# Columns of zeros multiplied ahead of known waits of TensorE in a two-layer diffusion trunk on eight cores

## The chip, the cores and the metric

The kernel runs on the 8 cores of one Trainium2 chip. Each core works on its own share of the tokens and none waits for another. The metric is the device time in microseconds of the slowest core. Cores 0 to 3 sit on one die, 4 to 7 on the other.

## What is computed

Two transformer layers with shared weights are run over prompt tokens (32 sequences of 256) and over latent tokens (2 sequences of 1024). Width 1024. Cut to what matters:

```python
def trunk_layer(x, cond, layer, common, mix, ctx_kv):
    sh1, sc1, g1, sh2, sc2, g2 = split(silu(cond) @ mod_w + mod_b)
    h = rms_norm(x, norm_g[0]) * (1 + sc1) + sh1
    mixed = mixer_conv_diff(h) if layer % 2 == 0 else mixer_window_gqa(h)
    x = x + g1 * rms_norm(mixed, norm_g[1])
    h = rms_norm(x, norm_g[2]) * (1 + sc2) + sh2
    gate, up = split(h @ w_gu)
    x = x + g2 * rms_norm((silu(gate) * up) @ w_down, norm_g[3])

def mixer_conv_diff(h):          # layer 0
    u, q, k, v = h @ w_in
    z = a * sigmoid(gt)          # a, gt = split(u); 512 channels
    conv_out = silu(layer_norm(depthwise_conv(z, width 31) + conv_b))
    o = softmax(q0 k0) v - lam * softmax(q1 k1) v    # 4 heads of 2 x 64
    return concat(conv_out, rms_norm(o)) @ w_out

def mixer_window_gqa(h):         # layer 1: 16 query heads, 4 key heads of 64
    # prompt: full attention; latent: a band of 128 to each side plus 256 cached keys,
    # a learned sink logit in each head's softmax
    return softmax(q k) v @ w_out
```

## The kernel before

Activations lie with channels on the 128 partitions, 8 tiles deep, and tokens along the free side. A core has three groups of tokens: g = 0 and 1 are its prompt tokens (512 each), g = 2 a window of 512 latent tokens, of which 256 are its own at the end (so layer 1's output part works on 256 columns for g = 2). Weights stream into a ring in SBUF by DMA.

The order on each engine is written out by hand. `pe_program`, `act_program`, `dve_program` are three lists with the same structure; an instruction waits for the numbered event of another engine. Side work is put between main work as generators, of which `pull(filler, n)` takes the next n steps. So the order never changes at run time, and a late event holds up all that is behind it on that engine.

The eight PSUM banks are given out by `bank(key, pool)`: it takes the next bank of its pool and, if that bank's last content hasn't been read yet, makes TensorE wait for the read. This wait stands ahead of whatever is written next.

What the change touches:

- `sum_part` multiplies a tile of ones (`ones_t`) with the squares of channel tile c, which ScalarE makes (L952), and adds it into one bank: after c = 7 the bank holds the sum that an RMS norm needs. Squares of a norm ahead of a sub-layer wait for VectorE's addition to the residual (L1399 and L1401). `norms` does this in steps 3 to 10 of its 22 for the norm `pre`.
- `ln_sums` does the same for the layer norm behind the convolution: four sums of copies, then four of squares, into a bank each (L439; ScalarE's squares are L1027).
- `p0_scores(i)` computes the scores of layer 0's prompt attention (L583) in banks 0 and 1, a sub-head each; i = 0 to 15 counts head and sequence.
- `p0_conv(i)` is the convolution: for channel tile c and tap group gi = i mod 4, seven or eight taps as matmuls with diagonal tiles that VectorE writes, for g = 0 into bank 2 and for g = 1 into bank 3 (L595). A new channel tile begins at i = 4, 8 and 12 and waits until ScalarE has copied the old one out of the bank (L1019).
- `turned` turns a finished head and writes it to bank 6 (L429); ScalarE reads it back at L1010.
- `out_s1(i)` multiplies the exponentials of latent head i in layer 1 with the values (L865). Two heads share bank 3, which VectorE reads (`heads_out`, L1487); only even i takes the bank anew. In `attn_s1` the loop of 16 heads pulls one step of the prompt's output projection (`out_b`, L464), two of the norm `na` and, from head 11 on, one of the norm `nb`. Scores of the next head are L850.

## Time and profile before

| | us |
|---|---|
| median of two timed runs | 1428.31 (1409.66 and 1446.95) |
| profiled execution, its own time | 1407.2 |
| span of its slowest core (core 6) | 1405.6 |
| spans of the eight cores | 1400.5 to 1405.6 |
| TensorE busy (matmuls) | 1231.9, 88% |
| ScalarE busy | 623.0, 44% |
| VectorE busy | 528.8, 38% |

The profiled execution took 1.6 us more than the span of its slowest core, from its first to its last instruction. A busy matmul in the profile is longer than the time after which the next one starts, because they overlap; so lengths of a row of matmuls are better taken from start to start. The granted clock of TensorE is given as a share of full speed: 1.00 is 2.4 GHz and 0.50 is 1.2 GHz, and a value between is a mean over the stretch.

### The profile page before, as it was taken

The page shows a single profiled execution, that of the slowest core. Times are in us where ns is not written, and L with a number is a line of the kernel's source. Part 1 is how long each engine was busy: PE and PEld are TensorE (multiplying, and loading weights), DVE is VectorE, ACT ScalarE, POOL GpSimd, SP SyncE. Part 2 cuts the span into 40 slices and gives each one's busy share as a digit, 9 for nine tenths or more (in the row PEclk, how much of TensorE's full clock was granted, in tenths as well). Part 3 has the DMA queues.
Part 4 walks back from the last instruction along what each step waited for, and adds up shares of the span by engine and source line. Part 5 has one row for each costly group of instructions (what it writes and reads, how often), then busy time and mean ns, then how long its engine had stood idle before and what let it go on. Part 6 is the DMA issues. An engine that isn't in the chain of part 4 may idle for free.

```text
span 1405.6 us, 20813 instructions; the slowest of 8 cores (1400.5 to 1405.6 us)
## 1 busy us (share of the span) xinstructions
PE 1231.9 (88%) x7322; PEld 604.7 (43%) x7322; DVE 528.8 (38%) x1079; ACT 623.0 (44%) x1178; POOL 93.5 (7%) x178
## 2 busy tenths in 40 slices
PE   2599998888889899999899999968787899999995
PEld 1234444343444344444344454434445355555543
DVE  1222465650753433111155202355656422012238
ACT  2254575446675554221146438647476431221122
POOL 1000001000000000000101101101000000000000
PEclk9989998999889899999999999979987999999998
DMA  9829857364767363433447749535402153334313
GB/s 173 166 45 210 196 91 127 45 104 64 120 104 114 55 103 64 81 60 61 69 82 120 121 102 165 101 76 90 75 1 42 20 86 63 55 57 75 57 32 135
DMA packets 38004, 126.60 MB, mean 90 GB/s; under 512 B 7696, under 2 KB 10896, under 8 KB 31376
## 3 DMA queue, kind: packets, MB, share of 16 engines
q0 software_dynamic: 27104, 103.43, 45.6%
q1 hardware_dynamic: 10800, 21.85, 5.2%
q8 instruction: 61, 1.00, 0.3%
q14 instruction: 39, 0.32, 0.1%
HBM read 217.16 MB, written 11.53 MB: 163 GB/s over the span
## 4 chain that ended last, share of the span: by engine, by line
PE 77%; DVE 6%; ACT 6%; DMA 6%; issue 5%; DVEq 0%; ACTq 0%; SPq 0%; POOLq 0%
PE ps L397 37%; PE ps L501 14%; PE ps L464 5%; PE ps L595 4%; PE ps L403 3%; PE ps L392 2%; PE ps L692 2%; DMA s_x<-xp 2%; DVE s_tdve L1399 2%; DMA s_ring<-modw 2%; PE ps L680 1%; PE ps L711 1%; ACT s_sqr L952 1%; PE ps L412 1%; DVE s_x L1401 1%
## 5 line engine op out<-in xcount | busy, mean ns | idle before, releaser
L397 PE MATMUL ps<-s_h,s_ring 128*128 128x512 bf16 (+1 forms) x2736 | 572.1, 368 | 18.1 <-ACT s_h L970 7.1
L397 PEld LDWEIGHTS ps<-s_h,s_ring 128*128 128x128 bf16 x2736 | 268.2, 99 | 304.9 <-issue 41.1
L1556 DVE TENSOR_TENSOR s_r<-s_tact,ps 128x512 bf16<-128x512 f32 (+1 forms) x114 | 72.4, 636 | 373.3 <-PE ps L397 340.9
L501 PE MATMUL ps<-s_r,s_ring 128*128 128x512 bf16 (+1 forms) x912 | 187.3, 361 | 4.8 <-DMA s_ring<-w_down 4.2
L1088 ACT ACTIVATE s_tact<-ps 128x512 f32<-128x512 f32 (+1 forms) x132 | 73.8, 560 | 242.6 <-PE ps L397 240.9
L974 ACT ACTIVATE s_m<-ps 128x512 f32<-128x512 f32 (+2 forms) x128 | 70.5, 551 | 158.8 <-PE ps L501 74.5
L501 PEld LDWEIGHTS ps<-s_r,s_ring 128*128 128x128 bf16 x912 | 89.1, 98 | 95.1 <-issue 8.8
L392 PE MATMUL ps<-s_sqr,s_ones 128*128 128x512 bf16 (+1 forms) x200 | 73.4, 398 | 42.6 <-ACT s_sqr L952 41.6
L952 ACT ACTIVATE s_sqr<-s_m 128x512 bf16<-128x512 f32 (+1 forms) x104 | 60.5, 592 | 72.2 <-DVE s_m L1564 65.0
L464 PE MATMUL ps<-s_h,s_ring 128*128 128x512 bf16 (+1 forms) x384 | 88.7, 380 | 2.5 <-ACT s_m L974 1.5
L992 ACT ACTIVATE s_m<-ps 128x512 bf16<-128x512 f32 x112 | 64.2, 595 | 49.9 <-PE ps L680 39.1
L1399 DVE SCALAR_TENSOR_TENSOR s_tdve<-s_m,s_mpar,s_rstd 128x512 f32<-128x512 f32 (+1 forms) x96 | 67.3, 701 | 37.6 <-ACT s_rstd L963 37.5
L952 ACT ACTIVATE s_sqr<-s_x 128x512 bf16<-128x512 f32 (+1 forms) x96 | 55.9, 604 | 53.3 <-DVE s_x L1401 29.7
L992 ACT ACTIVATE s_r<-ps 128x512 bf16<-128x512 f32 (+1 forms) x112 | 58.6, 565 | 27.0 <-PE ps L806 22.2
L595 PE MATMUL ps<-s_r,s_diag 128*128 128x512 bf16 x248 | 64.1, 416 | 5.7 <-ACT s_m L1019 5.7
L1894 POOL DMA_DIRECT2D s_ring<-w_gu x66 | 34.9, 530 | 494.9 <-PE ps L397 234.0
L1391 DVE SCALAR_TENSOR_TENSOR s_tdve<-s_x,s_mpar,s_rstd 128x512 f32<-128x512 f32 (+1 forms) x88 | 60.2, 722 | 17.3 <-ACT s_rstd L963 9.4
L1401 DVE TENSOR_TENSOR s_x<-s_x,s_tdve 128x512 f32<-128x512 f32 (+1 forms) x96 | 62.2, 648 | 10.4 <-DVE s_tdve L1399 0.5
L970 ACT ACTIVATE s_h<-s_tdve,s_mpar 128x512 bf16<-128x512 f32 (+1 forms) x88 | 59.6, 697 | 8.1 <-DVE s_tdve L1391 7.8
L464 PEld LDWEIGHTS ps<-s_h,s_ring 128*128 128x128 bf16 x384 | 37.8, 102 | 45.3 <-issue 12.0
L412 PE MATMUL ps<-s_sc,s_ring 128*128 128x2 bf16 x768 | 23.0, 164 | 38.0 <-ACT s_sc L1119 16.2
L1564 DVE TENSOR_TENSOR s_m<-s_m,ps 128x512 f32<-128x512 f32 (+1 forms) x48 | 30.8, 642 | 63.5 <-PE ps L501 61.2
(125 smaller groups left out, 1073.4 us busy)
## 6 DMA issues: line engine op xcount, KB each, us to landing
s_ring<-w_gu POOLq DMA_DIRECT2D x66, 512.0 KB, 6.4
s_ring<-modw POOLq DMA_DIRECT2D x24, 1024.0 KB, 11.1
s_ring<-w_down POOLq DMA_DIRECT2D x48, 352.0 KB, 5.6
s_ring<-w_in POOLq DMA_DIRECT2D x10, 1024.0 KB, 11.9
s_ring<-w_out POOLq DMA_DIRECT2D x8, 1024.0 KB, 10.2
s_x<-xp SPq DMA_DIRECT2D x2, 2048.0 KB, 26.4
s_ring<-w_q POOLq DMA_DIRECT2D x4, 1024.0 KB, 9.6
yT<-s_x SPq DMA_DIRECT2D x16, 256.0 KB, 2.0
```

The lines of the kernel that those rows point to most:

```text
L392: e.matmul(bk[:, 0:W], ones_t[:, :], SQ[(key, "sq", c)][:, 0:W], start=c == 0, stop=c == 7).then_inc(*PE_DONE.mark(*ev))
L397: m = e.matmul(out, wv[:, k, c0:c0 + 128], h[:, k, s0:s0 + W], start=k == 0, stop=k == 7)
L464: m = e.matmul(bk[:, 0:W], wv[:, k, (c % 4) * 128:(c % 4 + 1) * 128], hT[:, g, k, 0:W], start=k == 0, stop=k == 7)
L501: m = e.matmul(bk[:, 0:W], wv[:, j, :], hid(l, j, g, W), start=j == 0, stop=j == JH - 1)
L595: m = e.matmul(bk, dg[:, j - j0, :], zP[g][:, c, :, j:j + 256], start=j == 0, stop=j == 30)
L952: e.activation(out=buf[:, 0:W], in_=src, func=AF.Square, bias=0.0, scale=1.0).then_inc(*ACT_DONE.mark((key, "sq", c)))
L974: e.activation(out=out, in_=src, func=AF.Copy, bias=0.0, scale=1.0).then_inc(*ACT_DONE.mark(*marks, ("free", ev)))
L992: e.activation(out=p[:, 0:W], in_=PS[key][:, 0:W], func=AF.Exp, bias=0.0, scale=0.125).then_inc(*ACT_DONE.mark(pkey, ("free", key)))
L1088: e.activation(out=t[:, 0:W], in_=PS[key][:, 0:W], func=AF.Silu, bias=0.0, scale=1.0).then_inc(*ACT_DONE.mark(key + ("silu",), ("free", key)))
L1399: e.scalar_tensor_tensor(t[:, 0:W], M[:, g, c, 0:W], par(l, 2 if kind == "m" else 5, c, g), RS[(key, "rstd")][:, 0:W], ALU.mult, ALU.mult) ...
L1401: e.tensor_tensor(xT[:, g, c, x0:x0 + W], xT[:, g, c, x0:x0 + W], t[:, 0:W], ALU.add).then_inc(*DVE_DONE.mark(("x", key, c), ("free", (key ...
L1556: e.tensor_tensor(hid(l, j, g, W), TA[ks][:, 0:W], PS[ku][:, 0:W], ALU.mult).then_inc(*DVE_DONE.mark(("hid", l, g, j), ("free", ku), ("fre ...
```

## The change

A new tile `zero_t` of 128 x 2 holds zeros; VectorE fills it with one memset ahead of the ones. `hold(bk, n, W, first)` issues n matmuls of the ones with column 0 of that tile, repeated W times, into the bank that the next real matmul will write. With `first` they start the sum anew each time, without it they add zero to it; the real matmuls then give the same values as before. The numbers are written in by hand, place by place: 188 matmuls of 512 columns in all.

| place | matmuls of zeros |
|---|---|
| first scores of layer 0's prompt attention | 5 and 5 |
| convolution, new channel tile, before the first bank (into bank 6) | 8, three times |
| sums of the convolution's layer norm, three groups | 4 and 8 each |
| norms at layer 0's end, g = 0 and 1, before their first sum | 6 and 6 |
| latent norm at layer 1's start, before each of 8 sums | 4 each |
| prompt norms of layer 1, g = 0: every other sum; g = 1: each | 4 x 4; 5 and 7 x 3 |
| outputs of the latent attention, every even head | 4, eight times |

```diff
+    zero_t = sb("zero", [128, 2], BF16)
...
-        def sum_part(key, c, W, pool):
+        def hold(bk, n, W, first):
+
+            for _ in range(n):
+                e.matmul(bk[:, 0:W], ones_t[:, :], zero_t[:, 0:1].broadcast_to([128, W]), start=first, stop=first)
+
+        def sum_part(key, c, W, pool, held=0):
 
             bk = bank((key, "sum"), pool) if c == 0 else PS[(key, "sum")]
+            hold(bk, held, W, c == 0)
             w.wait_ge(*ready((key, "sq", c)))
...
                 bk = bank((what, g, "sum"), pool)
+                hold(bk, 4 if what == "lnx" else 8, 512, True)
...
-        def norms(post, pre, g, W, pool):
+        def norms(post, pre, g, W, pool, held):
             for u in range(NORM_UNITS):
                 if 3 <= u <= 10:
-                    sum_part(pre, u - 3, W, pool)
+                    sum_part(pre, u - 3, W, pool, held[u - 3])
...
                 bs = bank(("S", 0, i, j), (j,))
+                hold(bs, 5 if i == 0 else 0, 512, True)
...
             for g in range(2):
+                if gi == 0 and c > 0 and g == 0:
+                    bn = bank(("none", c), (6,))
+                    hold(bn, 7, 512, True)
+                    e.matmul(bn[:, 0:512], ones_t[:, :], zero_t[:, 0:1].broadcast_to([128, 512]), start=True, stop=True).then_inc(*PE_DONE.mark(("free", ("none", c))))
                 bk = bank(("conv", g, c), (2 + g,)) if gi == 0 else PS[("conv", g, c)]
...
-        na = norms(("f", 0, 0), ("a", 1, 0), 0, 512, (6,))
-        nb = norms(("f", 0, 1), ("a", 1, 1), 1, 512, (6,))
+        na = norms(("f", 0, 0), ("a", 1, 0), 0, 512, (6,), [6] + [0] * 7)
+        nb = norms(("f", 0, 1), ("a", 1, 1), 1, 512, (6,), [6] + [0] * 7)
...
             bo = bank(ok, (3,)) if hp == 0 else PS[ok]
+            hold(bo, 4 if hp == 0 else 0, 512, True)
             w.wait_ge(*ready(("vones1", 2)))
...
-        ns = norms(("f", 0, 2), ("a", 1, 2), 2, 512, (6,))
+        ns = norms(("f", 0, 2), ("a", 1, 2), 2, 512, (6,), [4] * 8)
...
-        na = norms(("m", 1, 0), ("b", 1, 0), 0, 512, (6,))
-        nb = norms(("m", 1, 1), ("b", 1, 1), 1, 512, (6,))
+        na = norms(("m", 1, 0), ("b", 1, 0), 0, 512, (6,), [4, 0] * 4)
+        nb = norms(("m", 1, 1), ("b", 1, 1), 1, 512, (6,), [5] + [3] * 7)
...
+        e.memset(zero_t[:, :], 0.0).then_inc(*DVE_DONE.mark())
         e.memset(ones_t[:, :], 1.0).then_inc(*DVE_DONE.mark("ones"))
```

The other calls of `norms` pass eight zeros. Line numbers behind the first edit move by 7 and more.

TensorE at the convolution's first new channel tile (i = 4): scores, taps, sums of squares, a turned head, outputs. Before:

```order
27 L583 MATMUL ps<-s_r 128x256 x4
28 L595 MATMUL ps<-s_r,s_diag 128x512 x16
29 L392 MATMUL ps<-s_sqr,s_ones 128x512 x2
30 L429 MATMUL ps<-s_identb,s_ob 128x128 x2
31 L610 MATMUL ps<-s_r,s_m 128x129 x8
```

The same place after:

```order
30 L592 MATMUL ps<-s_r 128x256 x4
31 L391 MATMUL ps<-s_zero,s_ones 128x512 x7
32 L604 MATMUL ps<-s_zero,s_ones 128x512
33 L608 MATMUL ps<-s_r,s_diag 128x512 x16
34 L399 MATMUL ps<-s_sqr,s_ones 128x512 x2
```

Eight matmuls of zeros stand between the scores and the taps, ahead of the taps' wait for bank 2; they wait for bank 6.

TensorE in the latent attention of layer 1, heads 0 to 2, before (L865 outputs, L850 scores, L464 projection, L392 sums):

```order
724 L865 MATMUL ps<-s_m,s_r 128x65 x10
725 L850 MATMUL ps<-s_m 128x128
726 L850 MATMUL ps<-s_m 128x256 x2
727 L850 MATMUL ps<-s_m 128x128
728 L850 MATMUL ps<-s_m 128x256 x2
729 L464 MATMUL ps<-s_h,s_ring 128x512 x8
730 L392 MATMUL ps<-s_sqr,s_ones 128x512 x2
731 L865 MATMUL ps<-s_m,s_r 128x65 x10
```

The same place after (L879 outputs, L863 scores, L472 projection, L399 sums):

```order
753 L391 MATMUL ps<-s_zero,s_ones 128x512 x4
754 L879 MATMUL ps<-s_m,s_r 128x65 x10
755 L863 MATMUL ps<-s_m 128x128
756 L863 MATMUL ps<-s_m 128x256 x2
757 L863 MATMUL ps<-s_m 128x128
758 L863 MATMUL ps<-s_m 128x256 x2
759 L472 MATMUL ps<-s_h,s_ring 128x512 x8
760 L391 MATMUL ps<-s_zero,s_ones 128x512 x4
761 L399 MATMUL ps<-s_sqr,s_ones 128x512 x2
762 L879 MATMUL ps<-s_m,s_r 128x65 x10
```

Four zeros stand before the first head's outputs, behind the wait for their bank, and four before the first of the two sums. Nothing else moved.

## Rows read from the trace of the kernel before

**Rows 1.** The page: its first line, TensorE's busy time, the granted clock in 40 slices.

```profile
span 1405.6 us, 20813 instructions; the slowest of 8 cores (1400.5 to 1405.6 us)
...
PE 1231.9 (88%) x7322; PEld 604.7 (43%) x7322; DVE 528.8 (38%) x1079; ACT 623.0 (44%) x1178; POOL 93.5 (7%) x178
...
PEclk9989998999889899999999999979987999999998
```

**Rows 2.** Waits of TensorE: total us, times, longest us.

```profile
PE ps L392 <- ACT s_sqr L952: 41.6, 31, 5.3
...
PE ps L865 <- DVE s_ob L1487: 3.9, 3, 1.9
```

**Rows 3.** Busy time in stretches; PE, PEld, DVE, ACT, POOL, then granted clock, DMA.

```profile
163.00:168.30 5.30, 5.30 (x17) 2.06 (x18) 0.79 (x2) 1.41 (x7) 0.00 (x0) 0.68 1.04 233
188.10:193.20 5.10, 5.10 (x18) 2.00 (x19) 2.89 (x5) 3.66 (x11) 0.00 (x0) 0.73 0.97 140
212.50:218.90 6.40, 6.40 (x20) 2.31 (x20) 2.83 (x4) 2.56 (x9) 0.00 (x0) 0.55 0.97 151
921.00:937.00 16.00, 8.37 (x57) 4.54 (x57) 14.00 (x31) 8.37 (x15) 0.00 (x0) 0.62 0.52 103
...
1052.00:1072.00 20.00, 13.10 (x113) 8.15 (x112) 15.54 (x41) 13.43 (x27) 0.00 (x0) 0.50 0.00 1
```

**Rows 4.** Timeline of TensorE, two stretches: start, length, what, count, idle before.

```profile
252.46 1.89 PE L397 MATMUL ps<-s_h,s_ring 128*128 128x512 bf16 x8
254.19 0.38 PE L420 MATMUL ps<-s_m,s_permb 128*128 128x512 bf16 x1
...
1020.34 3.56 PE L464 MATMUL ps<-s_h,s_ring 128*128 128x512 bf16 x8
1023.73 0.60 PE L392 MATMUL ps<-s_sqr,s_ones 128*128 128x512 bf16 x2
```

**Rows 5.** Timeline at the convolution's first new channel tile, and a later group.

```profile
160.41 0.47 ACT L1010 ACTIVATE s_h<-ps,s_lamw 128x256 bf16<-128x256 f32 x1 [1.76 <-PE ps L429]
...
162.99 5.31 PE L595 MATMUL ps<-s_r,s_diag 128*128 128x512 bf16 x16 [1.90 <-ACT s_m L1019]
...
175.38 3.64 PE L595 MATMUL ps<-s_r,s_diag 128*128 128x512 bf16 x16
```

**Rows 6.** Timeline of TensorE at the first scores.

```profile
135.38 0.40 PE L583 MATMUL ps<-s_r 64*128 64x256 bf16 x4 [0.94 <-ACT s_m L974]
137.87 0.86 PE L583 MATMUL ps<-s_r 64*128 64x256 bf16 x4 [2.09 <-ACT s_m L992]
138.67 5.32 PE L595 MATMUL ps<-s_r,s_diag 128*128 128x512 bf16 x16
```

**Rows 7.** Timeline of TensorE, the convolution norm's sums, second and third place.

```profile
262.46 4.01 PE L439 MATMUL ps<-s_sqr,s_ones 128*128 128x512 bf16 x8 [4.01 <-ACT s_sqr L1027]
...
471.83 4.22 PE L439 MATMUL ps<-s_sqr,s_ones 128*128 128x512 bf16 x8 [3.31 <-ACT s_sqr L1027]
```

**Rows 8.** Timeline of TensorE, the norms at layer 0's end.

```profile
722.10 0.59 PE L392 MATMUL ps<-s_sqr,s_ones 128*128 128x512 bf16 x2
...
760.84 0.55 PE L392 MATMUL ps<-s_sqr,s_ones 128*128 128x512 bf16 x1 [2.55 <-ACT s_sqr L952]
761.18 3.45 PE L397 MATMUL ps<-s_h,s_ring 128*128 128x512 bf16 x8
```

**Rows 9.** Timeline of TensorE behind the latent norm's last sum.

```profile
942.40 3.30 PE L464 MATMUL ps<-s_h,s_ring 128*128 128x512 bf16 x8
```

**Rows 10.** Timeline of TensorE, the latent attention of layer 1 and its projection.

```profile
1019.09 0.38 PE L392 MATMUL ps<-s_sqr,s_ones 128*128 128x512 bf16 x1 [1.66 <-ACT s_sqr L952]
...
1056.74 0.71 PE L865 MATMUL ps<-s_m,s_r 128*128 128x65 bf16 x10 [1.93 <-DVE s_ob L1487]
...
1077.36 1.03 PE L464 MATMUL ps<-s_h,s_ring 128*128 128x256 bf16 x8
...
1078.56 1.04 PE L464 MATMUL ps<-s_h,s_ring 128*128 128x256 bf16 x8
```

More of the change, by code:

```diff
@@ L716, in pe_program @@
         taps = s0_taps()
-        na = norms(("m", 0, 0), ("b", 0, 0), 0, 512, (7,))
-        nb = norms(("m", 0, 1), ("b", 0, 1), 1, 512, (7,))
+        na = norms(("m", 0, 0), ("b", 0, 0), 0, 512, (7,), [0] * 8)
+        nb = norms(("m", 0, 1), ("b", 0, 1), 1, 512, (7,), [0] * 8)
         pull(na, 1)
@@ L740, in pe_program @@
         out_s = mixed_out(0, 2, (0, 1, 2, 3, 4, 5), (7,))
-        ns = norms(("m", 0, 2), ("b", 0, 2), 2, 512, (6,))
+        ns = norms(("m", 0, 2), ("b", 0, 2), 2, 512, (6,), [0] * 8)
         for j in range(2):
@@ L899, in pe_program @@
                 pull(ps, 1 if i % 3 else 0)
-        ns = norms(("m", 1, 2), ("b", 1, 2), 2, 256, (6,))
+        ns = norms(("m", 1, 2), ("b", 1, 2), 2, 256, (6,), [0] * 8)
         pull(ps, 14)
```

## The prediction

> **What bounds the kernel now.** I read the head of the page first: TensorE is busy for 1231.9 of 1405.6 us, so the end is set by its own row of work plus what it waits for; the strip of clock digits shows that it is at the full 2.4 GHz almost everywhere, with dips [rows 1]. Then the list of waits: TensorE's longest total is for the squares that ScalarE makes for the norms (41.6 us in 31 waits), and three waits of 3.9 us in all are for a bank that VectorE has to empty in the latent attention [rows 2]. Last, the granted clock around those waits: behind a 1.90 us wait of the convolution (seen in [rows 5]) the next 5.3 us ran at a mean clock of 0.68, and the same in 212.5 to 218.9 (0.55), in 921 to 937 (0.62), and for all of 1052 to 1072 (0.50) [rows 3]. So a wait costs twice: itself, and a stretch at 1.2 GHz behind it. Only the second part can be won by filling it. Outside the added places nothing of the order changes.
>
> **The price of one added matmul.** Eight matmuls of 128x512 start 254.19 - 252.46 = 1.73 us before their follower, 0.216 us each, at the full clock; in the slow stretch from 1020.34 the eight and their follower give (1023.73 - 1020.34) / 8 = 0.424 us [rows 4]. The added ones have the same shape and one unchanged weight tile. 188 are added: 40.6 us at the full clock, 80 us at the half, if none of it were covered. The Trainium skill ("TensorE: Matmul & The Clock Gate", Back-to-back issue gap) gives about 131 ns per matmul at 512 columns in a real stream; the whole addition would then be 24.6 us, and each exposed term below 0.6 of what I put. The trace shows 216 ns here, and that is what I use.
>
> Two things decide each place: whether the matmuls end before what TensorE waited for arrives, and whether the wait stands behind them at all. A wait for the bank stands ahead of them, so it cannot cover them.
>
> **Convolution, three places of 8 (1.73 us each).** The wait before the 16 tap matmuls is 1.90 us for the old bank's copy by ScalarE. The bank that the zeros write (bank 6) is let go by the copy of 0.47 us that starts at 160.41, before TensorE stops [rows 5]. 1.73 fits into 1.90: no cost. The gain is the slow stretch. From 162.99 the 16 take 5.31 us; at full clock, from 175.38, the same 16 take 3.64 [rows 5]. So 1.7 us there. The third place's stretch, 6.40 us busy [rows 3], holds 20 matmuls, the 16 and four small ones: 2.8 less the same way; for the second, whose clock is the least low of the three (0.73), I take 1.3. Sum **-5.8 us**; bounds -5.8 and 0.
>
> **First scores, twice 5.** TensorE waits 0.94 us here, but ScalarE's copy out of bank 0 ends that wait, which is the bank's: the first five follow it. ScalarE's exponential of the first scores, with its table load, is then late by 1.08, and the second scores at 137.87, which wait for it, too. The second five lie beside the table load. Against +1.1 stands the first convolution group: it takes 5.32 us from 138.67, against 3.64 at full clock [rows 5, 6]: -1.7. Sum **-0.6 us** (bounds -1.7 and +1.1).
>
> **Sums of the convolution's norm, 4 and 8, three times.** These eight real matmuls are paced by ScalarE's squares, 4.01 us for eight where 1.73 would do. The 4 lie inside the wait before them. The 8 then stand in the middle of the pacing: 1.73 us of zeros, after which four sums run back to back (0.86) instead of 0.5 apart. In the first place I get 0.35 us later. In the second the wait is 4.01 us, the 4 fill 0.86 of it, and the clock should still fall; the 8 then begin slow at 0.424, and I take +1.5. In the third the wait is 3.31 and the four fill its head; if the clock holds, what follows wins 0.9, and if not, the eight lose 2 [rows 7]. Sum **+2.5 us** (bounds +1 and +5).
>
> **Norms of layer 0's end, 6 and 6.** The two sums that start at 722.10 have no idle time in front [rows 8]: six zeros stand on the path, +1.3. At 760.84 the wait is 2.55 us and takes the six whole, and the eight behind it, 3.45 us, become 1.89 as in [rows 4] if the clock holds: about -1.5 with the smaller bound -1.35. Sum **-0.1 us** (bounds -0.5 and +1.3).
>
> **Layer 1's latent norm under attention, eight times 4.** From 921 to 937 VectorE is busy for 14.0 of 16 us and TensorE for 8.4 [rows 3]; what TensorE waits for is ScalarE's square, and that waits for VectorE's sum. So seven of the eight cost nothing and the faster clock gives nothing either. The eighth stands right ahead of the eight matmuls at 942.40, which waited for nothing and are slow (3.30 us) [rows 9]. It costs 0.86 to 1.7, and a clock that holds gives back up to 1.5. I take **+0.5 us** (bounds -1.5 and +1.7).
>
> **Latent attention of layer 1.** (a) The zeros in front of an even sum of the prompt's norm lie ahead of the 1.66 us wait for the odd one at 1019.09: covered, and they should keep the slow stretch of eight matmuls at 1020.34 away: 3.39 - 1.73 = 1.66; the next turn of the loop has the same pair, so **-3.3** for both [rows 4, 10]. (b) The zeros before the outputs of heads 0, 2, 4, 6 stand after no wait, and everything behind, the scores, the exponentials, the output projection, moves with them: 4 x 0.86 = **+3.4**. (c) At heads 8 to 14 three waits, 3.9 us in all and the longest 1.93, are for the bank and so are ahead of the zeros [rows 2, 10]. There TensorE is slow throughout [rows 3]. 16 zeros before outputs and 8 before two sums make 24 x 0.216 = 5 us, and the small matmuls at full clock give about that back: 13.1 us of busy time in the 20 are at 0.50, half of it beside ScalarE and VectorE. I take **0** (bounds -5 and +5). (d) In the output projection of the latent tokens, eight groups of 256 columns, the path is 1078.56 - 1077.36 = 1.20 us a group [rows 10], with six times three zeros, 0.65 each, of which ScalarE's pace covers 0.2 to 0.3: **+2.5** (bounds +1 and +4). Sum **+2.6 us**.
>
> **Sum.** -5.8 - 0.6 + 2.5 - 0.1 + 0.5 + 2.6 = -0.9 us. The profiled execution took 1407.2 us beside its span of 1405.6; that makes **1406.3, say 1406 us**. The two timed runs lie at 1409.66 and 1446.95; the profiled one belongs to the lower, and their median of 1428.31 is the middle of a wide pair, not a level. I hold the forecast against the lower one. A change under 2% of this kernel, 28 us, is about what a measurement can't tell from none.
>
> **Rivals.**
> First, the zeros leave the clock where it is. The array sees a column of zeros again and again, and no row of this trace shows such a matmul, so whether the gate takes it as work is open. For it: all that is known is waits and real work. Against it: the sums with an unchanging tile of ones run at full clock like the rest [rows 8]. Then -5.8, -1.7, -1.5, -3.3 are lost (12.3), and the zeros of (c) and (d) and of the norm's sums cost 0.424 instead of 0.216 (24, 18 and 8 of them, 50 x 0.21), some 10 us more: 1406 + 12 + 10 = **1428 us**, slower, though within 2%. It decides from the first convolution place on: if that stretch stays under full clock, this is the case. The same page of the Trainium skill says of transposes that they do not count as busy for the gate (Part 4: PE-mode transpose), and sets the gate by how busy the array was (Part 1); by the first the kinds of work differ, by the second zeros count. No row here can show either for zeros.
>
> Second, the latent attention does not give back what it is given: in (c) the clock stays at 1.2 GHz or the chain through VectorE's bank takes each four zeros at full length, +5 to +8, and (d) comes at its +4. That ends at **1416 us**, slower. It decides at 1050 us.
>
> Third, the stretch from 1052 to 1072 and the projection behind it turn fast and the short waits shrink with them: -5 in (c), -1.5 at 942, +1 in (d), sums of norm at +1: 1406 - 5 - 2 - 1.5 - 1.5 = **1396 us**, faster. VectorE's 15.5 busy us in those 20 [rows 3] speak against it.
>
> **How the numbers follow.** Forecast 0.65, first rival 0.13, second 0.14, third 0.08. The range takes in all but the outermost parts of these: 1396 to 1428. Faster by over 2% would need 1379, which no case reaches: 0.02 for what I have not seen. Slower by over 2% needs 1436: only the first rival with every bound at its far end, 0.04. Within 2%: 0.94.
>
> **What would show it.** The convolution's three groups at 3.5 us with full clock, and no idle row in front but the zeros; the second scores 1.1 us later; the sums of the convolution's norm some 0.4 to 2 us longer; one idle-free sum at 722 with six zeros before it; the stretch of 921 to 937 as long as before, at a higher clock; 1050 to 1084 about as long as before. I am wrong if the clock dips stand where they stood, or if any place with a bank's wait ahead hides its zeros.

## The result, and the profile after the change

The changed kernel takes **1416.2 us** in the median of 13 runs against 1409.96 us for the kernel before in 12 runs: a ratio of 1.0039, 95% interval 1.0029 to 1.0049. It is slower by 0.4%, a small loss, but a real one. The forecast was 1406 us, about 4 us faster than the lower of the runs it was held against; the time fell on the second rival's figure. Single runs of both kernels lie up to 11% higher, in a disturbed state of the chip; the ratio leaves them out.

The head of the page after, with its clock digits, answers to [rows 1]:

```profile
span 1413.9 us, 21074 instructions; the slowest of 8 cores (1403.5 to 1413.9 us)
...
PE 1248.4 (88%) x7388; PEld 618.6 (44%) x7510; DVE 528.9 (37%) x1080; ACT 622.9 (44%) x1178; POOL 93.5 (7%) x178
...
PEclk9789999999888999999999999999898999999998
```

TensorE has the 188 further matmuls (its weight loads number 7510 instead of 7322; 122 matmul records are missing on this core), and the mean granted clock of the cores rose from 0.930 to 0.942 before to 0.951 to 0.961. So the change does what it says: the clock is higher, and the kernel is not faster. The slowest core here is core 2. The rows that follow are of core 6, which is the core of the rows ahead of the prediction, and whose records are complete. A dip, below, is a stretch of some us at half clock.

Stretches of core 6, busy time of PE, PEld, DVE, ACT, POOL, then granted clock, DMA share and GB/s. They answer to [rows 3]:

```profile
145.00:225.00 80.00, 77.33 (x678) 40.55 (x677) 53.05 (x136) 56.19 (x163) 3.70 (x7) 1.00 0.71 133
921.00:937.00 16.00, 11.28 (x81) 5.15 (x79) 13.59 (x31) 6.50 (x12) 0.00 (x0) 0.93 0.28 65
1052.00:1072.00 20.00, 13.87 (x123) 8.12 (x124) 14.48 (x38) 10.42 (x22) 0.00 (x0) 0.84 0.01 1
```

All 80 us of the convolution are at full clock. The latent attention is at 0.84 where it was at 0.50, and still got longer.

Waits of TensorE on core 6: total us, times, longest us. They answer to [rows 2]:

```profile
PE ps L399 <- ACT s_sqr L966: 31.9, 26, 5.3
PE ps L391 <- DVE s_ob L1501: 3.4, 3, 1.9
```

The wait for ScalarE's squares fell from 41.6 to 31.9 us, filled with zeros. The wait for VectorE's bank is still there, 3.4 us instead of 3.9, and it is now line 391, the zeros themselves, that waits.

**Where the time went.** ScalarE runs the same 1178 instructions in both kernels. So I took the start of the same ScalarE instruction in both traces as a milestone, on each of the eight cores, and compared the length of each stage between two milestones. Stages are named by core 6's times in the kernel before; the numbers are means over eight cores, in us.

| stage | what is added there | forecast | measured |
|---|---|---|---|
| 100 to 145 | first scores | -0.6 | -0.86 |
| 145 to 225 | convolution | -5.8 | -5.86 |
| 225 to 268, 467 to 546 | convolution's norm sums | +2.5 | +4.2 |
| 700 to 766 | norms at layer 0's end | -0.1 | +0.2 |
| 920 to 949 | latent norm under attention | +0.5 | +0.59 |
| 949 to 1050 | latent attention, (a) and (b) | +0.1 | +0.13 |
| 1050 to 1084 | latent attention, (c) and (d) | +2.5 | +5.66 |

The stages of the table add up to +4.1. The rest, where nothing is added, sums to +0.5: +0.5 in 289 to 467, +1.4 in 546 to 700, +0.2 in 766 to 821, -1.3 in 1107 to 1138, -0.7 in the start and +0.3 in the last 25 us, which every kernel with zeros shows. Together that is the +4.6 by which the mean of the spans went from 1403.7 to 1408.3 us. The slowest core lost 8.3 us between these two executions, 1405.6 to 1413.9, since the cores of the one lie 5.1 us apart and those of the other 10.4. That is no effect of the change: the kernel before was timed again beside the experiments, and in 44 of those executions its cores lie 5.8 to 13.9 us apart, while those of the changed kernel lie 6.9 to 13.3 apart. The medians are 6.2 us apart.

### The profile page after: what moved, and what is told of

The parts are those of the page before. It is cut to its first block, busy times and chain, and to the rows that moved or that the text cites. A ratio compares the mean times of both kernels' runs of the same rounds, so it can differ in the third digit from the quotient of the medians.

```text
span 1413.9 us, 21074 instructions; the slowest of 8 cores (1403.5 to 1413.9 us)
## 1 busy us (share of the span) xinstructions
PE 1248.4 (88%) x7388; PEld 618.6 (44%) x7510; DVE 528.9 (37%) x1080; ACT 622.9 (44%) x1178; POOL 93.5 (7%) x178
## 4 chain that ended last, share of the span: by engine, by line
PE 77%; DVE 6%; ACT 6%; DMA 6%; issue 5%; DVEq 0%; ACTq 0%; SPq 0%; POOLq 0%
PE ps L404 37%; PE ps L509 14%; PE ps L472 6%; PE ps L608 4%; PE ps L410 3%; PE ps L399 2%; PE ps L705 2%; DMA s_x<-xp 2%; PE ps L391 2%; DMA s_ring<-modw 2%; DVE s_tdve L1413 2%; PE ps L693 1%; PE ps L724 1%; PE ps L419 1%; DVE s_x L1415 1%
## 5 line engine op out<-in xcount | busy, mean ns | idle before, releaser
L404 PE MATMUL ps<-s_h,s_ring 128*128 128x512 bf16 (+1 forms) x2677 | 566.4, 368 | 21.9 <-ACT s_h L984 6.6
L509 PEld LDWEIGHTS ps<-s_r,s_ring 128*128 128x128 bf16 x912 | 89.3, 99 | 95.8 <-issue 10.2
L399 PE MATMUL ps<-s_sqr,s_ones 128*128 128x512 bf16 (+1 forms) x188 | 67.9, 384 | 34.8 <-ACT s_sqr L966 33.9
L472 PE MATMUL ps<-s_h,s_ring 128*128 128x512 bf16 (+1 forms) x374 | 84.1, 369 | 3.4 <-ACT s_m L988 1.5
L608 PE MATMUL ps<-s_r,s_diag 128*128 128x512 bf16 x248 | 56.5, 379 | 0.2
L472 PEld LDWEIGHTS ps<-s_h,s_ring 128*128 128x128 bf16 x384 | 37.1, 100 | 44.1 <-issue 9.1
```

The lines of the kernel that those rows point to most:

```text
L399: e.matmul(bk[:, 0:W], ones_t[:, :], SQ[(key, "sq", c)][:, 0:W], start=c == 0, stop=c == 7).then_inc(*PE_DONE.mark(*ev))
L404: m = e.matmul(out, wv[:, k, c0:c0 + 128], h[:, k, s0:s0 + W], start=k == 0, stop=k == 7)
L472: m = e.matmul(bk[:, 0:W], wv[:, k, (c % 4) * 128:(c % 4 + 1) * 128], hT[:, g, k, 0:W], start=k == 0, stop=k == 7)
L509: m = e.matmul(bk[:, 0:W], wv[:, j, :], hid(l, j, g, W), start=j == 0, stop=j == JH - 1)
L608: m = e.matmul(bk, dg[:, j - j0, :], zP[g][:, c, :, j:j + 256], start=j == 0, stop=j == 30)
```

## The rows behind the table

TensorE's timeline in the convolution (answers to [rows 5]) and at the first scores (to [rows 6]): start, length, what, count, idle before in brackets.

```profile
135.52 1.25 PE L391 MATMUL ps<-s_zero,s_ones 128*128 128x512 bf16 x5 [0.84 <-ACT s_m L988]
...
140.00 3.64 PE L608 MATMUL ps<-s_r,s_diag 128*128 128x512 bf16 x16
...
160.68 1.69 PE L391 MATMUL ps<-s_zero,s_ones 128*128 128x512 bf16 x7
162.21 0.38 PE L604 MATMUL ps<-s_zero,s_ones 128*128 128x512 bf16 x1
162.64 3.63 PE L608 MATMUL ps<-s_r,s_diag 128*128 128x512 bf16 x16
```

Of the 1.90 us of idle time 0.05 are left, and the 16 tap matmuls take 3.63 us instead of 5.31. The first five zeros stand behind the bank's wait and cost 1.08; the other five stand in a wait, and the first taps are at full clock (3.64 instead of 5.32).

The sums of the convolution's norm, second and third place (answers to [rows 7]):

```profile
256.78 2.14 PE L447 MATMUL ps<-s_sqr,s_ones 128*128 128x512 bf16 x4 [2.53 <-ACT s_sqr L1041]
258.72 3.62 PE L391 MATMUL ps<-s_zero,s_ones 128*128 128x512 bf16 x8
262.13 1.36 PE L447 MATMUL ps<-s_sqr,s_ones 128*128 128x512 bf16 x4
...
470.82 3.41 PE L391 MATMUL ps<-s_zero,s_ones 128*128 128x512 bf16 x8
474.02 1.23 PE L447 MATMUL ps<-s_sqr,s_ones 128*128 128x512 bf16 x4
```

The four zeros ahead of the first operand leave 2.53 us of idle time, the clock falls, and the eight in the middle run at half clock: (262.13 - 258.72) / 8 = 0.426 us each. The Trainium skill ("TensorE: Matmul & The Clock Gate", "Wait — 56ns, not 53.3ns?") has 426.7 ns for 512 columns at 1.2 GHz and 215.7 at 2.4. These rows agree with it, as do the 0.424 and 0.216 us of [rows 4]. The 131 ns that the prediction took from another section of the same page is seen in none of them.

The norms at layer 0's end (answers to [rows 8]):

```profile
719.49 1.47 PE L391 MATMUL ps<-s_zero,s_ones 128*128 128x512 bf16 x6
...
758.29 1.47 PE L391 MATMUL ps<-s_zero,s_ones 128*128 128x512 bf16 x6
761.00 0.38 PE L399 MATMUL ps<-s_sqr,s_ones 128*128 128x512 bf16 x1 [1.24 <-ACT s_sqr L966]
761.22 1.89 PE L404 MATMUL ps<-s_h,s_ring 128*128 128x512 bf16 x8
```

Six zeros at 719 have no idle time in front and are paid for; six at 758 shorten a wait of 2.55 us to 1.24, and the eight matmuls behind take 1.89 instead of 3.45 us.

The latent norm's last sum under attention (answers to [rows 9]):

```profile
938.10 1.89 PE L391 MATMUL ps<-s_zero,s_ones 128*128 128x512 bf16 x4
...
940.21 2.81 PE L472 MATMUL ps<-s_h,s_ring 128*128 128x512 bf16 x8
```

The last four zeros run at half clock here, and the eight matmuls behind them take 2.81 us instead of 3.30.

The latent attention of layer 1 and its output projection (answers to [rows 10]):

```profile
1053.78 1.86 PE L391 MATMUL ps<-s_zero,s_ones 128*128 128x512 bf16 x4 [1.94 <-DVE s_ob L1501]
1055.44 0.76 PE L879 MATMUL ps<-s_m,s_r 128*128 128x65 bf16 x10
...
1059.47 1.03 PE L391 MATMUL ps<-s_zero,s_ones 128*128 128x512 bf16 x4 [0.57 <-DVE s_ob L1501]
...
1065.33 1.03 PE L391 MATMUL ps<-s_zero,s_ones 128*128 128x512 bf16 x4 [0.88 <-DVE s_ob L1501]
...
1070.95 1.12 PE L472 MATMUL ps<-s_h,s_ring 128*128 128x256 bf16 x8 [0.68 <-DVE s_h L1505]
...
1077.95 1.04 PE L472 MATMUL ps<-s_h,s_ring 128*128 128x256 bf16 x8
...
1078.93 0.81 PE L391 MATMUL ps<-s_zero,s_ones 128*128 128x512 bf16 x3
...
1079.80 1.04 PE L472 MATMUL ps<-s_h,s_ring 128*128 128x256 bf16 x8
```

Before each of the three groups of zeros stands the wait for the bank that VectorE empties, so the zeros begin when the outputs could have begun. In the projection, one group is 1079.80 - 1077.95 = 1.85 us long where it was 1.20; the projection lasts from 1070.95 to 1085.59, 14.6 us, where it was 11.05.

The same places in the trace of before; the first is [rows 10]'s 1056.74:

```profile
1060.72 0.71 PE L865 MATMUL ps<-s_m,s_r 128*128 128x65 bf16 x10
...
1066.58 0.71 PE L865 MATMUL ps<-s_m,s_r 128*128 128x65 bf16 x10 [1.38 <-DVE s_ob L1487]
...
1071.25 0.37 PE L429 MATMUL ps<-s_identb,s_ob 128*128 128x128 bf16 x2 [2.77 <-DVE s_ob L1487]
1072.29 1.86 PE L464 MATMUL ps<-s_h,s_ring 128*128 128x256 bf16 x8 [0.68 <-DVE s_h L1491]
```

From the scores that stand just ahead of head 10's outputs to the projection's first matmul it was 18.94 us, on every core to 0.02. In the changed kernel it is 1.6 us longer on two cores and 2.6 to 2.7 on six, mean 2.4, and the projection is 3.3 longer. On core 6 the outputs of head 10 come 1.66 us later behind their scores, those of head 12 another 0.92 (1.7 on six cores), those of head 14 nothing more, although nine zeros stand between; and from there to the projection it is 1.0 us shorter.

## The experiments

Twelve kernels were run, seven of them (those without a ratio) once. Where a number of a stage is given, it is the same comparison of ScalarE's milestones as above, mean of eight cores against the kernel before, one execution of each. Where nothing was changed, stages still scatter: 248 to 268 by 0.0 to +0.8 in the mean, 1015 to 1050 by -0.8 to +0.2 and up to 3.3 on a single core, 1050 to 1084 by 0.0 to +0.3, 546 to 700 by up to 4.5 on a single core.

### Does the convolution's part give its gain alone?

The three places of eight zeros stay (in `p0_conv`); every other place is taken out:

```
-                hold(bk, 4 if what == "lnx" else 8, 512, True)
-                hold(bs, 5 if i == 0 else 0, 512, True)
-            hold(bo, 4 if hp == 0 else 0, 512, True)
  and all lists [6]+[0]*7, [4]*8, [4,0]*4, [5]+[3]*7  ->  [0]*8
```

> Only the three times eight zeros ahead of the convolution's bank are left. Theory A (each place acts for itself: a wait that is covered costs nothing and saves the slow stretch behind it): the stretch from the first taps to the last head of the prompt attention is 5.9 us shorter on every core, nothing else changes by more than the shift of the clock's dips, time 1410.0 - 5.9 = 1404, ratio 0.996. Theory B (what is won early is given back later, by waits for weights that arrive at a fixed time or by a wider spread of the cores): the same local 5.9 us, but the time ends at 1408 to 1411, ratio 0.999 to 1.001.

Measured: 0.9961 of the kernel before (0.9943 to 0.9978). The stage 145 to 225 is 4.63 us shorter in the mean: -5.2 to -6.3 on six cores, but only -1.7 and -1.3 on cores 3 and 4, where one dip of the clock stayed. So the convolution's step holds, less what two cores kept, and the loss of the whole change is made elsewhere.

### Is it the latent attention that takes it back?

The changed kernel without the zeros before the latent outputs and before the last norm's sums, (b), (c) and (d):

```
-            hold(bo, 4 if hp == 0 else 0, 512, True)
-        nb = norms(("m", 1, 1), ("b", 1, 1), 1, 512, (6,), [5] + [3] * 7)
+        nb = norms(("m", 1, 1), ("b", 1, 1), 1, 512, (6,), [0] * 8)
```

> The changed kernel without the zeros before the outputs of the latent attention and without those before the g = 1 norm's sums; those before the g = 0 norm's even sums stay. Theory A (places add up): 1014 to 1050 becomes 3.3 us shorter than before the change instead of 0.9 longer, 1050 to 1084 as long as before the change instead of 5.7 longer, time 1416.2 - 9.9 = 1406, ratio 0.997. Theory B (the loss is the spread of the cores that any change of timing brings): the local times change the same way, the time stays above 1411, ratio 1.001 or more.

Measured: 0.9989 (0.9961 to 1.0016). Taking (b), (c) and (d) out is worth about 0.5% (1.0039 against 0.9989). Stage by stage: 1050 to 1084 falls from +5.66 to +0.30. 1015 to 1050, where (a) is now alone, is -3.3 us on the five cores that had two dips there before, -1.7 on the one with one dip and 0.0 on the two that had none. So the forecast's term (a), read from core 6, holds on the cores with two dips; the mean is -2.27. With (b) back in, the same five cores read -0.1 (with cores 2 and 3 at +3.2): on top of (a), (b) costs 3.2, forecast 3.4. The norm sums stay at +2.75 and +1.43.

### The outputs alone, and the last sums alone

Two kernels, each the kernel before with one part of the change. First the zeros before the latent outputs only, `hold(bo, 4 if hp == 0 else 0, 512, True)`:

> Only the eight times four zeros before the latent attention's outputs. Theory A (zeros behind a bank's wait stand on the path): 1014 to 1050 longer by 4 x 0.86 = 3.4 us less what a clock that holds gives back (at most 3.3); 1050 to 1084 longer by 1 to 3 us, since four zeros are issued at 0.42 us each right behind the bank's wait and the clock comes back only after them. Rival C (they do no harm there, the loss of 5.7 us is the projection's alone): 1050 to 1084 unchanged within 0.5 us.

Then the list `[5] + [3] * 7` for the last norm's sums only:

> Only the 5 and 7 x 3 zeros before the g = 1 norm's sums. Theory A: the output projection of the latent tokens, 11.05 us for its eight groups before, becomes 14 to 15 us, because a group with three zeros takes 1.85 us instead of 1.2 to 1.5; 1050 to 1084 longer by 3 to 4 us, 1014 to 1050 unchanged. Rival C would give 5.7 us here.

Measured: the outputs alone make 1050 to 1084 longer by 2.57 us (+1.1 to +3.2), the sums alone by 3.20 (+2.3 to +4.0). Together 5.8, and the change had 5.66: in the mean the two add.

In 1015 to 1050 the places do not add. There the outputs' zeros, (b), without (a), read the same as (a) and (b) together: -0.1 us on the five cores, +3.2 on cores 2 and 3, and no core has a dip between 1010 and 1049 us. The zeros of (b) take the dips away themselves and so pay for themselves where two dips stood; (a) beside them adds nothing.

TensorE's timeline on core 1 of the first kernel, the three places from 1050 us on:

```profile
1051.39 1.86 PE L391 MATMUL ps<-s_zero,s_ones 128*128 128x512 bf16 x4 [2.14 <-DVE s_ob L1499]
...
1057.09 1.87 PE L391 MATMUL ps<-s_zero,s_ones 128*128 128x512 bf16 x4
...
1064.03 1.86 PE L391 MATMUL ps<-s_zero,s_ones 128*128 128x512 bf16 x4 [1.75 <-DVE s_ob L1499]
```

Each of them meets the clock at half and so takes 1.66 us, as at 1053.78 in the changed kernel (1055.44 - 1053.78), where four at full clock would be 4 x 0.216 = 0.86. The middle one has no wait before it at all. Of the 5 us that the three take, 2.0 come back ahead of the projection: it begins 21.90 us behind head 10's scores on this core instead of 18.94. And a group of the projection in the second kernel:

```profile
1083.80 1.04 PE L471 MATMUL ps<-s_h,s_ring 128*128 128x256 bf16 x8
...
1085.65 1.04 PE L471 MATMUL ps<-s_h,s_ring 128*128 128x256 bf16 x8
```

Nothing is idle: 1.85 us a group, 0.65 more than 1.20, the whole length of three zeros. The eight zeros before the two sums ahead of the projection, a part of (c), cost nothing in this kernel: up to the projection it is as long as before to 0.1 us on every core.

### Is it the place of the wait, or the zeros as such?

The outputs-only kernel with the last four of its eight places moved ahead of the wait for bank 3, into bank 5:

```
+            if hp == 0 and i >= 8:
+                bn = bank(("none2", c), (5,))
+                hold(bn, 3, 512, True)
+                e.matmul(bn[:, 0:512], ...zeros...).then_inc(free mark)
             bo = bank(ok, (3,)) if hp == 0 else PS[ok]
-            hold(bo, 4 if hp == 0 else 0, 512, True)
+            hold(bo, 4 if hp == 0 and i < 8 else 0, 512, True)
```

> The kernel before with only the zeros of layer 1's latent outputs, but in the last four of the eight heads' pairs they are moved: bank 5 takes them, ahead of the wait for bank 3, instead of bank 3 behind that wait. The run with all eight behind the wait (outputs only) was 2.57 us longer than before from 1050 to 1084 us, mean of the eight cores. Theory A (the bank's wait is the one that ends last there, so zeros behind it begin only when the work could have begun): zeros ahead of it fill the wait that stands anyway, and that stretch comes out within 0 to +1 us of before, while 1015 to 1050 us stays as with all eight behind (-0.1 on five cores, +3.2 on those without the dips). Rival (any zeros there delay the chain, wherever they stand, since TensorE is what the stretch waits for): +2.5 us again.

Measured: +1.79 us in 1050 to 1084, between the two. The expectation of 0 to +1 failed. Up to the projection it is 1.15 us longer on every core, where the outputs behind the wait made it 2.6. The timeline of core 6 shows what is left:

```profile
1058.20 1.46 PE L391 MATMUL ps<-s_zero,s_ones 128*128 128x512 bf16 x3
1059.46 0.63 PE L870 MATMUL ps<-s_zero,s_ones 128*128 128x512 bf16 x1
1059.88 0.76 PE L881 MATMUL ps<-s_m,s_r 128*128 128x65 bf16 x10
```

This is the pair of heads that begins with head 12. Ahead or behind makes no difference there, because there is nothing to wait for: four zeros at half clock put the outputs 1.68 us later (1058.20 to 1059.88). In the trace of before the outputs of head 12 at 1060.72 follow the scores after 0.05 us. The pairs that begin with heads 10 and 14 had 1.93 and 1.38 us of wait and took their zeros in it. So the theory was amended, and the next kernel puts zeros at pairs 10 and 14 only (`i in (10, 14)`), none at 12 and none at the early places:

> The kernel before with four zeros only at the pairs of heads 10 and 14 of the latent outputs, in bank 5 ahead of the wait for bank 3. In the trace of before those two places wait 1.93 and 1.38 us; pair 12, which also got zeros in the change, waits 0.05 us there, and in the run with the zeros moved ahead its four zeros ran at half clock and set the next work 1.87 us later. Theory A (the place without a wait is what costs): from 1050 to 1084 us 0 to +0.6 us against before, where the run with the last four places moved ahead had +1.8. Rival (any zeros at all change the phase of the clock so that the projection at 1072 us starts slower, and that is what costs): +1.2 to +2 again. From 1015 to 1050 us nothing changes.

Measured: +0.30 us in 1050 to 1084 (-0.8 to +1.4), as much as kernels show that add nothing there. Up to the projection it is as long as before on every core, to 0.11 us. So of the 2.6 us that the outputs' zeros cost up to the projection, some 1.5 were for standing behind the bank's wait at the pairs of 10 and 14, and 1.15 for the pair of 12, where there is no wait. But nothing is won either. On core 1 the wait behind the outputs has only become longer, and the projection still starts at half clock:

```profile
1071.57 0.37 PE L436 MATMUL ps<-s_identb,s_ob 128*128 128x128 bf16 x2 [3.57 <-DVE s_ob L1502]
1072.62 1.86 PE L471 MATMUL ps<-s_h,s_ring 128*128 128x256 bf16 x8 [0.68 <-DVE s_h L1506]
```

Up to the projection the stage is paced by the chain through VectorE: it is busy for 15.5 of 20 us in [rows 3], TensorE's waits there are for its work, and a wait saved on TensorE comes back at the transpose, 3.57 us where it was 2.77. A kernel with a faster VectorE was not run.

### The last transpose

Ten zeros of 256 columns before the transpose at 1071, `turned(("O", 1, 2, 7), (4,), 10)`, in its own bank:

> The kernel before with ten zeros of 256 columns only ahead of the last transpose of the latent attention (bank 4), which waits 2.77 us at 1071 us in the trace of before; the projection behind it then begins at half clock (1.87 us for its first eight matmuls instead of 1.03). Theory A (zeros fill this wait and the clock is back when the projection begins): 1050 to 1084 us -1.2 us, with -1.6 to -0.8 as bounds. Rival one (the clock stays at half since the 0.68 us wait behind the transpose and the low use before it decide): 0. Rival two (ScalarE and VectorE, not TensorE, set the projection's pace): 0, with the clock up.

```profile
1067.89 2.29 PE L391 MATMUL ps<-s_zero,s_ones 128*128 128x256 bf16 x10 [1.89 <-DVE s_den L1493]
1069.98 0.42 PE L437 MATMUL ps<-s_identb,s_ob 128*128 128x128 bf16 x2
1071.08 1.68 PE L472 MATMUL ps<-s_h,s_ring 128*128 128x256 bf16 x8 [0.68 <-DVE s_h L1503]
```

Measured: +0.52 us in that stage, not -1.2. I had taken 2.77 us for a wait for the transpose's input. 1.89 of it is the wait for its bank (4), and the zeros stand behind that, as they did before the outputs. What is left is 0.88 us for 2.09 us of zeros, which exposes 1.2 (1.25 measured, on every core); the faster projection gives 0.7 back in the mean.

### The convolution's norm sums

The changed kernel with one line edited; all zeros go before the first operand, in one piece:

```
-                hold(bk, 4 if what == "lnx" else 8, 512, True)
+                hold(bk, (0, 15, 14)[g] if what == "lnx" else 0, 512, True)
```

> The changed kernel with another placing in the sums of the convolution's norms alone: none in the first place and none ahead of the second operand's sums, 15 in one piece ahead of the sums at 258 us and 14 at 471 us, where VectorE's first operand is waited for (4.0 and 3.3 us of idle before). In the changed kernel 248 to 268 us came out 2.46 us longer than before and 467 to 546 us 1.4 us longer. Theory A (the eight zeros of the second operand are not covered, since its squares are ready when the first operand's sums end; and four ahead of the first are too few to keep the clock): 248 to 268 us comes out at -0.5 to +0.3 us against before and 467 to 546 us at -1.2 to 0. Rival (what costs there is the work of ScalarE and VectorE behind a slower release, not the zeros' own time): both stay over +1 us.

```profile
252.16 3.42 PE L391 MATMUL ps<-s_zero,s_ones 128*128 128x512 bf16 x15 [0.46 <-DVE s_tdve L1523]
255.72 4.01 PE L447 MATMUL ps<-s_sqr,s_ones 128*128 128x512 bf16 x8
```

Measured: 248 to 268 from +2.46 to -0.16, 467 to 546 from +1.4 to -1.0. The zeros leave no idle time in front of the first sum, and the eight sums take the 4.01 us that ScalarE's pace gives them. So 5.0 us lay only in where these zeros stood: the 3.85 that the two stages lost, and 1.2 of gain.

### Versions with covered places only

First: the convolution's zeros as in the change; eight in bank 6 between the first two pairs of scores; 15 and 14 before the norm sums; ten before the sum at 761; `[4, 0] * 4` in the second attention; none elsewhere.

> The kernel before with zeros only where the runs so far say that they are covered: eight before each new pair of convolution banks as in the change; eight in bank 6 between the first and the second pair of scores, where bank 0's wait of 2.09 us stands, instead of five behind each wait; 15 and 14 in one piece ahead of the convolution's norm sums at 258 and 471 us; 10 ahead of the last norm's first sum of layer 0 at 761 us; and the latent norm's 4 in every second sum under layer 1's second attention as in the change. None with the latent stage's outputs. Theory A (the failed terms are those whose zeros stood behind the wait that ends last): convolution -5.9, first scores -1 to -2, norm sums -1, layer end -0.5, together some -8 us, so 0.994 of the kernel before with 0.991 to 0.998 as bounds, and faster than the convolution alone (0.9961). Rival (each of these places is already bound by another engine, and only the convolution gives): 0.996, the same as the convolution alone.

Measured: **0.9947** (0.9931 to 0.9963). It beats the kernel before; against the convolution alone it is 0.14% better, with intervals that overlap. First scores -1.95 us and norm sums -1.0 came as expected; 723 to 766 gave -1.57 where -0.5 was expected, and 1015 to 1050 -2.26. The convolution gave only -3.56 instead of -5.9: five cores kept -0.8 to -3.3, four of them with a dip. So the expected ratio was met by terms whose errors cancel. Core 6 shows what let it in:

```profile
185.33 3.15 PE L391 MATMUL ps<-s_zero,s_ones 128*128 128x512 bf16 x7 [1.48 <-ACT s_h L1025]
...
188.69 4.63 PE L607 MATMUL ps<-s_r,s_diag 128*128 128x512 bf16 x16
```

The zeros themselves waited 1.48 us, for bank 6 and ScalarE's read of it; the clock fell before they came, and they ran at half.

Second: the same with three edits.

```
-                    bn = bank(("none", c), (6,))
-                    hold(bn, 7, 512, True) ...
+                    if c < 3:
+                        hold(PS[(("a", 0, 2) if c == 1 else "aT", "sum")], 8, 512, False)
+                    else: (bank 7, eight zeros and a free mark)
+        (ten zeros in bank 7 between turned(("O", 0, 14)) and turned(("O", 0, 15)))
-            turned(("O", 1, 2, 7), (4,))
+            turned(("O", 1, 2, 7), (4,), 10)
```

> The kernel of the covered places once more, with three edits: the convolution's zeros go into bank 7 (in the first two places added as zeros to the open sums of norms there, without any wait; in bank 6 they waited up to 1.48 us for ScalarE's read on four of eight cores, and those cores kept 0.8 to 3.3 us instead of 5.8 to 6.3); ten zeros in bank 7 ahead of the convolution's last transpose, which waits 2.60 us for bank 6 at 238 us; and ten of 256 columns ahead of the last latent transpose. Theory A (each fills a wait that ends elsewhere): the convolution -5.8 us on all cores, 225 to 248 us -1.3 to -2.6, 1050 to 1084 us -1.2, together 4 to 6 us below the kernel of the covered places, so 0.991 of before with 0.988 to 0.994 as bounds. Rival (the other engines' chain sets the pace at the last two): 0.9935.

```profile
229.83 2.12 PE L391 MATMUL ps<-s_zero,s_ones 128*128 128x512 bf16 x9
...
232.78 1.89 PE L404 MATMUL ps<-s_h,s_ring 128*128 128x512 bf16 x8
```

Measured: **0.9906** (0.9874 to 0.9937), cores from 1385.5 to 1395.5 us in the profiled run, 0.9% below the kernel before. 225 to 248 gave -1.6 or -1.7 on every core: of the wait of 2.60 us at 238 us 0.42 is left, and the first eight matmuls behind it take 1.89 us instead of 3.01. The last transpose again gave nothing in its own stage (+0.39). The convolution gave -4.93 in the mean: -5.7 and more on four cores, -3.2 to -5.0 on the others, and no dip on any. So bank 6 was not the whole cause.

### What scatters the convolution's gain

ScalarE's timeline on core 6 of the last kernel, one of the four that fell back:

```profile
174.52 1.15 ACT L974 ACTIVATE s_sqr<-s_m 128x512 bf16<-128x512 f32 x2 [5.18 <-DMA s_m<-xt]
```

It waits 5.18 us for the transfer of the other latent tokens, and everything queued behind it on ScalarE, the copies that free the banks among it, is late. Going back through the profiled runs with zeros in the convolution, this sorts the cores of all of them. Where this wait was over 3.5 us, the stage kept -0.6 to -3.8 us; where it was under 2 us, -5.7 to -6.3; between, -4.8 to -5.9 with -3.3 once. The changed kernel's profiled run had one such wait, of 1.61 us, and so its -5.86 on all cores. In the kernel before, only one core met it (2.58 us). To test it, the first half of the tokens is loaded ahead of the wait for the second group's stores:

```
         for g in range(2):
             w.wait_ge(*ready(("stored", 0, g, "v")))
             w.wait_ge(*ready(("v", 0, g, 3, "kept")))
-        for g in range(2):
             e.dma_start(out=M[:, g, 4:8, :], in_=xt_d[...])
```

> The last kernel of covered places with one edit on SyncE: the first half of the other latent tokens is loaded as soon as the first group's values are stored, instead of both halves after the stores of both groups. In the profiled runs so far the convolution's stage kept less than 5 us of its gain on exactly those cores where ScalarE, at 172 to 178 us, waited over 3 us for this transfer (4.6, 4.6, 3.3 and 5.2 us on cores 0, 3, 4 and 6 of the kernel before this edit, which gave -3.8, -3.8, -5.0 and -3.2; the others, at most 0.6 us, -5.7 to -6.3). Theory A (the transfer is what lets single cores fall back): ScalarE waits at most 1 us there on all cores and 145 to 225 us is -5.7 to -6.3 on all eight; about 1 us less in the time, ratio 0.990. Rival (the second half is what is late, issued as late as ever behind the stores, or the transfers are slow because weights are loaded beside them): the waits stay at 3 to 5 us on three or four cores and the ratio at 0.9906.

Measured: the stage is -5.50, cores from -4.5 to -5.9. Waits of over 3 us are left on two cores, 4.38 us on core 2 (-4.5) and 3.59 on core 6 (-4.8). That is between the two: the waits got rarer, not gone, and one execution of each kernel does not say how much of it is the edit. The link between the wait and the lost gain rests on the sorting of the cores; that the transfer causes it is likely, not shown. The ratio is 0.9906 as before the edit, with a narrower interval (0.9889 to 0.9922); its runs lie within 2.1 us of one another. This is the best kernel of the study with the one before it. And the same edit in the kernel before:

> The kernel before with the same edit on SyncE and nothing else. In the profiled run of before ScalarE waited for this transfer on one core only, 2.58 us on core 3, since it comes to the tokens later. Theory A: nothing changes, 145 to 225 us 0.0 +/- 0.5 us on every core, so the transfer is a bound that only the faster convolution meets. Rival: the earlier transfer collides with the stores or the weights and the stage from 100 to 145 us gets longer by over 0.5 us.

Measured: +0.03 us in 145 to 225 and -0.1 in 100 to 145: nothing, as Theory A had it. So the edit by itself gives nothing without the zeros.

## Why the prediction was wrong, step by step

**What the sum stood on.** The forecast was for -0.9 us, hardly a change; it was added to the one profiled execution, 1407.2 us, while the kernel before has its median at 1409.96. Of the 10.2 us between 1406 and 1416.2, 2.8 are this start, 5.0 are the steps below, and the rest lies in the stages where nothing was added and in which core is the slowest.

**What bounds the kernel.** Right for the waits that were named: each cost itself and a slow stretch behind it, and the second could be won. In the convolution and at the first scores the gain is what was put on it.

**Price of a zero.** Right: 0.22 us at full clock, 0.40 to 0.43 at half. That zeros keep the clock up was open, with 0.13 on the other side; it is settled by the convolution at 1.00 over 80 us. The first rival is out. (131 ns would be 0.61 of 216, not below 0.6 as the prediction has it.)

**Convolution.** -5.8 forecast, -5.86 measured, on all cores. The mechanism is right; that the size came out so exactly is in part luck of this execution. Four other kernels with the same zeros here gave -3.6 to -4.8, with the transfer of the latent tokens late on two to five cores. I did not see this: TensorE gets to that place some us earlier, ScalarE's next input does not.

**First scores.** -0.6 forecast, -0.86 measured; its two parts, +1.1 and -1.7, were +1.09 and -1.95.

**Norm sums.** +2.5 forecast, +4.2 measured, inside its bounds of +1 and +5. The sign and the mechanism were right, the size was not: in the third place I left open whether the clock would hold, and took +0.65, what is left of the sum; it did not hold (+1.4). In the second, zeros at half clock cost +2.5 instead of the 1.5 taken.

**Layer 0's end.** -0.1 forecast, +0.2 measured, as a mean of unlike cores. On the cores 2, 4 and 7 the stage 700 to 766 reads -0.3 to -0.4, and -2.6 on core 0. On the four others it reads +1.3 to +1.4, because the clock fell behind another wait, of 2.20 us at 737 us, that had let it stand before.

**Latent norm.** +0.5 forecast, +0.59 measured.

**Latent attention.** This is the step that failed. (c) was put at 0, with the words that the small matmuls at full clock give back what the zeros take; measured up to the projection it is +2.4. The clock did rise, from 0.50 to 0.84, and part was given back, but not the four zeros at half clock behind the bank's wait of head 10 (1.66 us) nor, on six cores, the four before head 12, where there is no wait (1.7 us). Right places alone bring this to 0.0, and nothing below: where the next wait is for VectorE, TensorE's speed is not won but waited away. The prediction had the row for that (15.5 of 20 us), used it against the third rival, and did not use it against its own (c). It had also read three waits of 3.9 us in all as if each late pair had one; they are 0.62, 1.93 and 1.38 us at heads 8, 10 and 14. (d) was put at +2.5 with the idea that ScalarE's pace covers 0.2 to 0.3 us of each group. The groups were 1.85 instead of 1.20 us, so it covered none, and the projection is +3.3. Together 3.2 us more than forecast, which with the 1.7 of the norm sums is 4.9 of the 5.0 us between the forecast's sum of -0.9 and the table's +4.1.

(a) and (b) together came out at +0.13 for +0.1, and that is luck. As separate terms, -3.3 and +3.4, they do not exist: (b)'s zeros alone already take the dips away, so (a) beside them is worth nothing. And -3.3 was read from core 6, while two cores had no dips. 1015 to 1050 reads +0.93 in the mean; 949 to 1015, mostly ahead of these zeros, gave 0.79 back.

**The second rival** ended at the right time, 1416 us, by coincidence. It put (c) at +5 to +8 and (d) at +4; measured were +2.4 and +3.3. Its mechanism was half right: the zeros behind the bank's wait were paid in full, but the rest of its loss is the norm sums and the start at 1407.2.

**What stays open.** The stage 546 to 700, where TensorE waits 2.6 to 4.5 us for a transfer of the down projection's weights, reads +1.4 us in the mean (-1.6 to +4.4 by core), though no kernel has zeros near it. The six kernels without zeros in the convolution read +0.2 to +0.5 there, the seven with them +0.4 to +1.4, 1.0 in the mean. So it looks as if some of what the convolution wins were waited away there, but each is one execution, and no kernel was run to test it.

## What to carry to other kernels

Before filling a wait, ask which of the waits at that place ends last and in which order they stand: filler helps only ahead of the last one, in a bank that is free already, and a place whose wait is near zero pays for the filler. Keeping the clock up was worth something only where TensorE sets the pace: in the latent attention, where VectorE is busy for 15.5 of 20 us, a faster TensorE just waited longer. Two fillers that cure the same dip count once. Filler in better chosen places turned 0.4% slower into 0.9% faster.

## What the runs showed of the hardware

Matmuls whose moving operand is one column of zeros, read again and again, keep the granted clock like real ones (1.00 over 80 us of convolution).

The same wait does not always bring the clock down. TensorE's timeline of core 6 behind the same wait of 2.20 us, in the kernel before and in the changed one:

```profile
738.28 0.59 PE L392 MATMUL ps<-s_sqr,s_ones 128*128 128x512 bf16 x2 [2.20 <-ACT s_sqr L952]
738.71 1.89 PE L397 MATMUL ps<-s_h,s_ring 128*128 128x512 bf16 x8
```

```profile
736.75 0.59 PE L399 MATMUL ps<-s_sqr,s_ones 128*128 128x512 bf16 x2 [2.20 <-ACT s_sqr L966]
737.18 3.54 PE L404 MATMUL ps<-s_h,s_ring 128*128 128x512 bf16 x8
```

Eight equal matmuls take 1.89 us in the one and 3.54 in the other, and no zeros stand between the two waits. In the kernel before, the eight matmuls ran at full clock behind this wait on seven of the eight cores; in the changed one on two wholly and on two nearly, and on four mostly at half. Likewise a wait of 1.66 us at 1019 was followed by a dip on core 6 of the kernel before [rows 4, 10] and by none on cores 2 and 3. What one core's dips promise should be given as a range, and read on all cores first.
